# Router products with stationary router columns, and expert outputs handled by halves of the width

## The diff under test

The router's columns become the stationary operand and the 256 tokens the moving one. The 8 blocks of the width are dealt to 2 column groups of 64 (layer 0) or 4 of 32 (layers 1 and 2), each of which accumulates in its own partitions; ScalarE copies the sums out of PSUM, and a product with a 0/1 matrix adds the groups and turns the result to one token per partition. That matrix is made once by VectorE from the identity. In the mixtures the down product makes the first half of the width of each load before the second, the first half is signalled by itself, and the high part, scatter and final addition go by halves.

```diff
...
+    c.router_part = sig("router_products", [(m, k) for m, in ml for k in range(KD)])
+    c.router_in = sig("router_products_in", ml)
...
-    c.out_high, c.out_low, c.scattered = sig("slots_out_high", halves), sig("slots_out_low", halves), sig("slots_scattered", each)
+    c.first_half = sig("slots_out_first_half", each)
+    c.out_high, c.out_low, c.scattered = (sig(f"slots_{n}", halves) for n in ("out_high", "out_low", "scattered"))
...
@@ -970,6 +974,8 @@
     vector_scale(c, ("memory", 1), memory_rows(c, 1), c.normed_memory)
 
     vec.wait_ge(c.rows_turned1, 1)
+    vec.tensor_reduce(c.select_one[:, :], c.ident.rearrange("p (g e) -> p e g", g=2), AX.X, ALU.add)
+    vec.tensor_reduce(c.select_two[:, :], c.ident.rearrange("p (g e) -> p e g", g=4), AX.X, ALU.add)
     vec.tensor_copy(c.channel[:, :], c.psum[:, 4, 0:c.n_rows])
     vec.tensor_copy(c.taps_b[:, :], c.psum[:, 4, 128:128 + TAPS_B * CA]).then_inc(c.channel_in, 1)
     vec.wait_ge(c.channel_in, 1)
@@ -1101,13 +1108,31 @@
     r.most = sb("moe0_most", [P, 2], stack)
 
 
-def tensor_route(c, b, name, at, n):
-    tensor_wait_columns(c, name)
-    for t in range(TT):
-        for k in range(KD):
-            last = mm(c, c.psum[:, b, t * n:(t + 1) * n], c.cols[:, k, t * P:(t + 1) * P],
-                      c.route_w[:, k, at:at + n], k == 0, k == KD - 1)
+
+ROUTER = {0: (0, 64, 5)}
+ROUTER.update({l: (GROUPS + E1, 32, 0) for l in range(1, L2 + 1)})
+
+
+def tensor_route(c, m, part, select, b, n):
+
+    pe = c.pe
+    at, width, bank = ROUTER[m]
+    groups = P // width
+    tensor_wait_columns(c, ("ffn", m))
+    for k in range(KD):
+        g = k % groups
+        mm(c, c.psum[g * width:(g + 1) * width, bank, 0:T], c.route_w[:, k, at:at + width], c.cols[:, k, :],
+           k < groups, k >= KD - groups).then_inc(*c.router_part.next(m, k))
+    pe.wait_ge(*c.router_in.of(m))
+    for t in range(TT):
+        last = mm(c, c.psum[:, b, t * n:(t + 1) * n], part[:, t * P:(t + 1) * P], select)
     return last
+
+
+def scalar_route(c, m, part):
+    for k in range(KD):
+        c.act.wait_ge(*c.router_part.of(m, k))
+    c.act.activation(part[:, :], c.psum[:, ROUTER[m][2], 0:T], ACT.Copy).then_inc(*c.router_in.next(m))
 
 
 def tensor_positions(c, m, E, chosen):
@@ -1132,7 +1157,7 @@
 def tensor_route_one(c):
     r = c.r1
     c.pe.wait_ge(*c.small_loaded)
-    tensor_route(c, 4, ("ffn", 0), 0, GROUPS + E1).then_inc(c.logits, 1)
+    tensor_route(c, 0, r.part, c.select_one[:, 0:GROUPS + E1], 4, GROUPS + E1).then_inc(c.logits, 1)
     tensor_warm(c, 0, 16)
     tensor_positions(c, 0, E1, r.chosen)
     mm(c, c.psum[:, 6, 0:E1], c.ones, r.chosen[:, 0, :], True, False)
@@ -1141,6 +1166,7 @@
 
 def scalar_route_one(c):
     r = c.r1
+    scalar_route(c, 0, r.part)
     c.act.wait_ge(c.logits_in, 1)
     c.act.activation(r.ge[:, :, 0:GROUPS], r.les[:, :, 0:GROUPS], ACT.Exp).then_inc(c.group_exp, 1)
     scalar_keep_rows(c, 0, 0)
@@ -1302,15 +1328,21 @@
     return product
 
 
-def tensor_narrow(c, s):
-    def product(e, f, w):
-        r = rows_of(s, e)
+def tensor_down(c, s, q):
+
+    batch = side_by_side(q, s.per)
+    for load in range(2):
+        rows = [tensor_load(c, c.weights.first("down", s.m, e, load)) for e in batch]
         for half in range(2):
-            last = mm(c, c.psum[r, DOWN[half], :], s.hiddenT[:, f, r], w[:, half * 512:(half + 1) * 512],
-                      f == 0, f == KF - 1)
-        return last
-
-    return product
+            cs = slice(half * 512, (half + 1) * 512)
+            for j in range(len(rows[0])):
+                for e, (k, w) in zip(batch, [r[j] for r in rows]):
+                    r, f = rows_of(s, e), load * len(rows[0]) + k
+                    last = mm(c, c.psum[r, DOWN[half], :], s.hiddenT[:, f, r], w[:, cs], f == 0, f == KF - 1)
+                    if half == 1 and j == len(rows[0]) - 1:
+                        last.then_inc(c.used, 1)
+            if half == 0 and load == 1:
+                last.then_inc(*c.first_half.next(s.m, q))
 
 
 def tensor_pick(c, s, q):
@@ -1324,13 +1356,14 @@
 
 
 def tensor_scatter(c, s, q):
-    for t in range(TT):
-        pT = s.pickT[:, q % 2, t * P:(t + 1) * P]
-        for half in range(2):
-            o, cs = c.psum[:, OUT[2 * t + half], :], slice(half * 512, (half + 1) * 512)
+    for half in range(2):
+        cs = slice(half * 512, (half + 1) * 512)
+        c.pe.wait_ge(*c.out_low.of(s.m, q, half))
+        for t in range(TT):
+            o, pT = c.psum[:, OUT[2 * t + half], :], s.pickT[:, q % 2, t * P:(t + 1) * P]
             mm(c, o, pT, s.y_high[:, cs], q == 0, False)
             last = mm(c, o, pT, s.y_low[:, cs], False, q == s.n - 1)
-    last.then_inc(*c.scattered.next(s.m, q))
+        last.then_inc(*c.scattered.next(s.m, q, half))
 
 
 def tensor_experts(c, s):
@@ -1345,7 +1378,6 @@
                 pe.wait_ge(*c.pick_kept.of(m, q - 1))
             tensor_halves(c, s, "gate", q, tensor_wide(c, s, GATE, q))
         if q >= 2:
-            pe.wait_ge(*c.out_low.of(m, q - 2, 1))
             tensor_scatter(c, s, q - 2)
         if q + 1 < n:
             tensor_gather(c, s, q + 1)
@@ -1358,7 +1390,7 @@
             tensor_pick(c, s, q)
         if 1 <= q <= n:
             pe.wait_ge(*c.slots_in.of(m, gathered, 1))
-            tensor_halves(c, s, "down", q - 1, tensor_narrow(c, s))
+            tensor_down(c, s, q - 1)
         if q < n:
             pe.wait_ge(*c.hidden_in.of(m, q))
             for f in range(KF):
@@ -1412,7 +1444,7 @@
                               ALU.mult).then_inc(*c.hidden_in.next(m, q))
             vec.wait_ge(*c.picks.of(m, q))
             if q >= 2:
-                vec.wait_ge(*c.scattered.of(m, q - 2))
+                vec.wait_ge(*c.scattered.of(m, q - 2, 1))
             vec.tensor_copy(s.pickT[:, q % 2], c.psum[:, PICKED, 0:T])
             for i in range(s.per):
                 r = rows_of(s, i)
@@ -1422,23 +1454,26 @@
             vector_build_pick(c, s, q + 2)
     if m == 0:
         vector_scale(c, ("memory", 2), memory_rows(c, 2), c.normed_memory)
-    vec.wait_ge(*c.scattered.of(m, n - 1))
-    for t in range(TT):
-        for half in range(2):
-            cs = slice(half * 512, (half + 1) * 512)
+    for half in range(2):
+        vec.wait_ge(*c.scattered.of(m, n - 1, half))
+        cs = slice(half * 512, (half + 1) * 512)
+        for t in range(TT):
             last = vec.tensor_tensor(c.x[:, t, cs], c.x[:, t, cs], c.psum[:, OUT[2 * t + half], :], ALU.add)
-        last.then_inc(*c.x_added.next("moe", m, t))
+            if half == 1:
+                last.then_inc(*c.x_added.next("moe", m, t))
 
 
 def scalar_experts(c, s):
     act, m, n = c.act, s.m, s.n
     for q in range(n + 2):
         if q >= 2:
-            act.wait_ge(*half_done(c, s, "down", q - 2))
+            act.wait_ge(*c.first_half.of(m, q - 2))
             act.wait_ge(*c.pick_kept.of(m, q - 2))
             if q >= 3:
-                act.wait_ge(*c.scattered.of(m, q - 3))
+                act.wait_ge(*c.scattered.of(m, q - 3, 1))
             for half in range(2):
+                if half == 1:
+                    act.wait_ge(*half_done(c, s, "down", q - 2))
                 act.activation(s.y_high[:, half * 512:(half + 1) * 512], c.psum[:, DOWN[half], :], ACT.Copy,
                                scale=s.slot_w[:, q % 2, 0:1]).then_inc(*c.out_high.next(m, q - 2, half))
         if 1 <= q <= n:
...
 def tensor_route_two(c, r):
     pe, l = c.pe, r.l
-    tensor_route(c, 4, ("ffn", l), GROUPS + E1 + (l - 1) * E2, E2).then_inc(*c.logits2.next(l))
+    tensor_route(c, l, r.part, c.select_two[:, (l - 1) * E2:l * E2], 4, E2).then_inc(*c.logits2.next(l))
...
 def scalar_route_two(c, r):
+    scalar_route(c, r.l, r.part)
     c.act.wait_ge(*c.rstd.of(("ffn", r.l)))
```

More of the change, by code:

```diff
@@ L310, in program @@
     c.route_w = sb("route_weights", [P, KD, N_ROUTE])
+    c.select_one, c.select_two = sb("select_router_one", [P, 64]), sb("select_routers", [P, 32])
     c.route_bias = sb("route_bias", [P, GROUPS + E1])
@@ L1084, in route_one_memory @@
     c.r1 = r
+    r.part = sb("route_products", [P, T], stack)
     r.lg = sb("route_logits", [P, TT, GROUPS + E1], stack)
@@ L2502, in route_two_memory @@
     r.l = l
+    r.part = sb(f"r{l}_products", [P, T], stack)
     r.aff = sb(f"r{l}_affinity", [P, TT, E2], stack)
```

## The program it belongs to

```python
# layer 0: 4 group columns and 32 expert columns decide the experts of each token
p_group = softmax(t @ w_route_group + b_route_group)
g_idx = argmax(p_group)
le_sel = (t @ w_route_expert + b_route_expert).reshape(-1, 4, 8)[g_idx]
top_v, top_i = top_k(softmax(le_sel), 2)
for e in range(32):
    act = silu(t @ w1[e]) * (t @ w3[e])
    out = out + combine[:, e:e + 1] * (act @ w2[e])

# layers 1 and 2: 16 columns; each expert takes 32 tokens
affinity = softmax(h @ w_router)
gate, idx = top_k(swapaxes(affinity, 1, 2), 32)
y = (silu(x_in @ w_gate) * (x_in @ w_up)) @ w_down * gate     # x_in = h[idx]
out = zeros.at[idx].add(y)
```

## The kernel as it stood

| what | before |
|---|---|
| time, median of 3 (range) | 1472.53 us (1463.01 to 1472.82) |
| profiled execution: time, span | 1464.8 us, 1463.5 us |
| mean granted TensorE clock, share of full speed | 0.94 |
| TensorE products, weight loads (busy) | 1255.1 us (86%), 683.5 us (47%) |
| VectorE, ScalarE, GpSimd (busy) | 386.3, 212.5, 65.5 us |
| DMA | 462.63 MB, mean 316 GB/s |
| DMA in the first expert stage, 200 to 600 us | 421 GB/s, TensorE 99.55 to 100 us of each 100 us |
| DMA in the last expert stage, 1262 to 1440 us | 419 GB/s, TensorE 112.70 us of 178 us, granted clock 0.85 |

### Profiler output for the unedited kernel

How to read it: one execution, slowest core, us unless ns; L and a number is a source line. 1 busy time by engine, 2 the same in 40 slices (tenths; PEclk the granted TensorE clock), 3 DMA queues, 4 the chain that set the end, 5 groups by cost and what they waited for, 6 DMA issues and landing times.

```text
span 1463.5 us, 15999 instructions
## 1 busy us (share of the span) xinstructions
PE 1255.1 (86%) x6660; PEld 683.5 (47%) x6660; DVE 386.3 (26%) x979; ACT 212.5 (15%) x467; POOL 65.5 (4%) x119
## 2 busy tenths in 40 slices
PE   6999899999999999989999887656699988956554
PEld 5886644454454454364666542212246565412111
DVE  1791411111111111122733421000046333210002
ACT  3022200100100100121431300000015222000001
POOL 0000000000000000001320100000013110000000
PEclk9999999999999999989999997887799998988877
DMA  8953589999999999996404379999992235799994
GB/s 273 393 202 123 199 356 421 421 421 421 421 422 421 421 421 421 418 380 221 142 30 144 109 302 421 422 421 421 407 390 91 65 108 201 326 421 420 422 422 186
DMA packets 89350, 462.63 MB, mean 316 GB/s; under 512 B 13578, under 2 KB 15804, under 8 KB 39612
## 3 DMA queue, kind: packets, MB, share of 16 engines
q1 hardware_dynamic: 88988, 460.52, 78.6%
q10 hardware_dynamic: 288, 1.05, 0.2%
HBM read 460.49 MB, written 1.05 MB: 315 GB/s over the span
## 4 chain that ended last, share of the span: by engine, by line
PE 37%; issue 33%; DMA 20%; DVE 5%; ACT 2%; SPq 2%; POOL 1%; ACTq 0%; POOLq 0%; DVEq 0%
PE psum L612 35%; DMA weight_ring<-w_gate 7%; DMA weight_ring<-w_down 7%; DMA weight_ring<-w_up 3%; DMA moe_spare_slot<-w_down 2%; SPq L548 2%; PE psum L1738 1%; ACT columns L742 1%; PE psum L692 1%; POOL l_head_stats L2269 0%; ACT normed_rows L2193 0%; ACTq L1599 0%; DVE columns L750 0%; DVE r_affinityT L2562 0%; DVE residual L1429 0%
## 5 line engine op out<-in xcount | busy, mean ns | idle before, releaser
L612 PE MATMUL psum<-weight_ring,moe_slots 128*32 128x512 f32 (+1 forms) x1728 | 311.2, 650 | 57.4 <-DMA weight_ring<-w_gate 33.2
L612 PEld LDWEIGHTS psum<-weight_ring,moe_slots 128*32 128x32 f32 (+1 forms) x1728 | 92.8, 131 | 241.8 <-issue 236.7
L612 PE MATMUL psum<-weight_ring,moe_hiddenT 128*64 128x512 f32 (+1 forms) x768 | 164.5, 712 | 48.0 <-DMA weight_ring<-w_down 39.8
L612 PE MATMUL psum<-weight_ring,columns 128*128 128x512 f32 (+2 forms) x416 | 150.8, 521 | 2.8 <-ACT columns L742 2.8
L612 PE MATMUL psum<-columns,weight_ring 128*128 128x256 f32 x576 | 127.8, 383 | 7.4 <-ACT columns L742 7.4
L612 PEld LDWEIGHTS psum<-columns,weight_ring 128*128 128x128 f32 x576 | 110.1, 192 | 23.7 <-ACT columns L742 8.6
L612 PEld LDWEIGHTS psum<-weight_ring,moe_hiddenT 128*64 128x64 f32 (+1 forms) x768 | 52.9, 139 | 138.9 <-issue 138.7
L1442 ACT ACTIVATE moe_out_high<-psum,moe_slot_weight 128x512 fp32r<-128x512 f32 x48 | 30.3, 683 | 563.5 <-PE psum L612 563.5
L612 PEld LDWEIGHTS psum<-weight_ring,columns 128*128 128x128 f32 x416 | 76.1, 193 | 72.3 <-issue 67.2
L1399 DVE SCALAR_TENSOR_TENSOR moe_out_low<-psum,moe_slot_weight,moe_out_high 128x512 fp32r<-128x512 f32 x48 | 33.8, 746 | 256.2 <-ACT moe_out_high L1442 256.2
L1383 DVE TENSOR_TENSOR moe_slots<-psum,width_gains 128x512 f32<-128x512 f32 x48 | 33.2, 691 | 250.6 <-PE psum L612 250.6
(11 more groups left out here) (274 smaller groups left out, 1273.1 us busy)
## 6 DMA issues: line engine op xcount, KB each, us to landing
weight_ring<-w SPq DMA_DIRECT2D x156, 1024.0 KB, 19.8
weight_ring<-w_up SPq DMA_DIRECT2D x59, 1024.0 KB, 19.4
weight_ring<-w_gate SPq DMA_DIRECT2D x53, 1024.0 KB, 26.1
weight_ring<-w_down SPq DMA_DIRECT2D x44, 1024.0 KB, 26.6
weight_ring<-w_in SPq DMA_DIRECT2D x18, 1024.0 KB, 14.3
columns<-w SPq DMA_DIRECT2D x9, 1024.0 KB, 17.8
squares<-w SPq DMA_DIRECT2D x9, 1024.0 KB, 20.0
memory_keys_values<-w SPq DMA_DIRECT2D x9, 1024.0 KB, 19.4
```

Source lines behind the costliest of these rows:

```text
L612: return c.pe.matmul(o, lhsT, rhs, start=start, stop=stop)
```

## On the chip

The edit saved 1.3% of the run time.

| what | before | after |
|---|---|---|
| time, median of four (range) | 1471.45 us (1463.01 to 1472.82) | 1448.5 us (1447.97 to 1455.24) |
| profiled execution, span | 1463.5 us | 1447.2 us |
| mean granted clock | 0.94 | 0.937 |

The ratio of the times is 0.9866, 95% interval 0.9819 to 0.9914. Of the median before that is 19.7 us less, between 12.7 and 26.6 us; the two medians themselves lie 23.0 us apart, the two profiled executions 16.3 us.

The account below looks back on a forecast made before the run. Routing was taken to lie on the path, with the weight stream stalled on a full ring. Savings of 3.9 + 3.5 + 3 + 2.4, about 13 us of 1472.5 us, led to 1458 us, range 1446 to 1470 us.

Parts of the forecast that it names:

- a time within 1%: Whole kernel: time within 1% of before, chance 0.53, against 0.40 for faster by over 1% and 0.07 for slower.
- The ends: Ends of the three mixtures: early first half hides split and two additions, starts scatter earlier; saves 2.4, about 3, 3.5 us.
- The scatter: End of the last mixture: a 3.5 us step in series after the split, to start about 2 us earlier.
- The routers: Routing before each mixture: 3.72 us falls to 3.0 us once and 2.1 us twice, together 3.9 us saved.
- nothing else runs on TensorE until the experts are chosen: Routing in each mixture: it lies on the path, so its savings of 3.9 us together count.
- Inside the stages nothing should move: Within the mixtures, before their ends: no change, since scatters come a gate product after their inputs.
- The way to a slower kernel, loss of the two-abreast overlap: First-stage down passes: new order doubles 7.14 us in 16 steps, about 1587 us; given little; slower by over 1%: 0.07.

## Afterwards

### Why the prediction was right, and which terms were off

The forecast was 1458 us, 1446 to 1470 us, from a sum of about 13 us (1472.5 less 13 is 1459.5, so the forecast lies a little below its own sum). Measured were 1448.5 us, and 19.7 us less by the ratio, with 12.7 to 26.6 us as its interval. The sign and the mechanism held; the measured gain is larger than the sum. The likeliest outcome by the forecast's own chances, a time within 1%, did not come: it was 1.3% less.

**The main cause** is the order of work at the ends of the three mixtures, with the router second. With the halves alone the kernel took 0.9938 (0.9909 to 0.9968) of the time before, 9.1 us less; with the router alone 0.9951 (0.9927 to 0.9975), 7.2 us less; with both 0.9866. The two add up to 16.3 us, within the interval of the whole. The medians do not settle which is larger, the traces do: from the last down pass to the last addition of the third mixture the four kernels with the old ends took 6.96 to 8.50 us, and the three with the whole halves 4.17 to 4.19 us; in the second mixture, up to the first new column, it was 7.55 to 9.04 us against 5.02 to 5.06 us, and the first mixture, from its first gate pass to the columns after it, went from 455.85 to 457.39 us down to 452.86 to 452.89 us. That is 8.2 to 12.9 us for the halves, whatever clock each trace met. For the router, its start to the first gate pass summed over the mixtures is 63.9 us in the mean of three traces with the old one and 59.1 us in the mean of four with the new one, 4.9 us less before rounding.

- *The ends, forecast at 3.5 us for the third mixture, 3 us for the second, 2.4 us for the first: right at equal clock.* With 12 idle products ahead of the last down weights of the second and third mixture, in the kernel before and in the changed one, these passes ran at full clock in both; then the ends were 2.8, 2.6 and 3.0 us shorter, 8.4 us where 8.9 us were forecast. Both halves of the idea work: with the old order of the passes, but the scatter and the additions still split, the three places lost 1.2, 1.2 and 2.3 us again.
- *What the sum left out: the clock behind a wait.* In the two profiled executions the later ends fell by 5.2 and 5.7 us (from the first gate pass on), 5.5 us more than at equal clock. Of that, 1.5 and 1.6 us are the last down passes themselves, 6.43 and 6.52 us before, 4.92 and 4.93 us after; most of the rest is the scatter. The passes' part is not the new order: with the halves alone the third mixture's took 6.28 us, and in the kernel before with the idle products 3.68 us. TensorE had waited 5.6 to 6.3 us for weights, the passes start at the half level (1.2 GHz), and where the clock comes back differs from run to run. So this part of the gain was the luck of these two executions. The Trainium skill, "TensorE: Matmul & The Clock Gate", section "What's actually happening", says that the throttle is the default state, that activity releases it and that the moment depends on where the first matmul lands; the 4.92 to 6.52 us of the same passes agree.
- *The scatter was priced at 3.5 us as if that were its cost.* That was its price at the granted clock of 0.55. Behind its wait of 2.3 to 2.4 us the old scatter ran at half speed in four of the eight later ends traced with it, in 3.50 to 3.62 us, against 2.13 or 2.14 us in the other four. With that wait gone it ran at full clock in all six later ends of three traces. That the wait is the reason is not shown: with the old order of the passes a wait of 1.7 us was left, and the scatter ran at full clock there too, in two ends.
- *The routers, forecast to save 0.7, 1.6 and 1.6 us: right for the choice of the experts, but the first saving was lost again.* The passes cost 1.95 us two abreast and 1.07 us four abreast, forecast 1.8 and 0.9 us, and the work on the first pick matrix began 0.54, 1.89 and 1.50 us earlier in the profiled pair. The Trainium skill, "TensorEngine Tiling (Array Packing)", section "Theoretical Speedup", gives up to 2 and up to 4 times for these two widths; the step from 1.95 to 1.07 us agrees nearly with its ratio. Part of the saving is clock as well: a low stretch of the clock began in or right behind the old router in all nine places traced; with 128 columns in each of its passes, where none did, that work began 13.95, 12.21 and 12.20 us after the router's start, against 13.37, 10.89 and 11.01 us with the new router alone, 3.1 us in all where 3.9 us were forecast; to the first gate pass it is 2.8 us in place of 4.9 us. The forecast also said that nothing else runs on TensorE until the experts are chosen; idle products do, and in the first mixture the gain was taken back behind them. TensorE ended them earlier, waited 1.50 us for the choice, and the gather then ran at a clock of 0.70 and took 5.35 us, where it had run at 1.00 and taken 3.81 us, so that the first gate pass came 20.38 us after the router's start instead of 19.38 us. The windows of the gather (length, busy time and count of TensorE, its weight loads, VectorE, ScalarE and GpSimd, then granted clock, DMA share, GB/s), before and then after:

```profile
177.20:182.70 5.50, 3.91 (x34) 3.75 (x36) 2.20 (x9) 0.00 (x0) 0.00 (x0) 1.00 0.23 97
```

```profile
177.20:182.70 5.50, 5.35 (x32) 5.19 (x32) 0.73 (x2) 0.00 (x0) 0.00 (x0) 0.70 0.12 49
```

- *"Inside the stages nothing should move": right where the weights set the pace.* From the first gate pass to the last down passes the second mixture took 196.47 us before and 196.72 us after, the third 193.91 and 193.96 us; TensorE waits for weights there. In the first mixture, where TensorE has no slack, something did move: 32 down passes take 7.09 us in the new order and 7.14 us in the old, in every step, and by the 14th of its 16 scatters that is 0.8 us (417.21 and 416.45 us after the first gate pass), part of the 3.0 us above.
- *The way to a slower kernel, loss of the two-abreast overlap: did not come.* The same 7.14 and 7.09 us show it.

The profiled pair is accounted for: of the 16.3 us between the two spans, 3.0 us are the first mixture, 5.2 and 5.7 us the later ends and 2.1 us the three routers. What stays open is the measured time: 11.2 us of terms at equal clock (8.4 and 2.8 us) stand against the ratio's 19.7 us. About 5.5 us of the profiled pair are the clock at the later ends; what the clock makes up in the other runs, the intervals are too wide to say.

### What to carry to other kernels

Where a pipeline's last step drains in series (product, split, scatter, addition), make the product finish one part of its output early and let each later step go by that part: the drain of the last mixture fell from 7.0 to 8.5 us in four traces down to 4.2 us in each of three. Before a row prices a step, read the granted clock in its window: the scatter's 3.5 us were 2.1 us at full clock, and another execution of the same step may meet another clock. A gain ahead of a fixed chain on another engine can turn into idle time of TensorE, and the next product may pay for it in clock: in the five traces in which TensorE waited 1.5 us for the first choice the gather took 5.29 to 5.44 us, in the three without that wait 3.81 us. In those three the clock had fallen earlier, in or right at the end of the router, so the traces do not tell the wait from that.

### What the hardware showed that was not expected

TensorE was busy by the profile and yet clocked down here: in the old router, 32 passes with full weight loads and 36 columns each (16 in the later layers), the engine was busy for 6.30 of 6.30 us in one trace and the granted clock was 0.56. All nine such routers had a low stretch beginning in them or within 0.4 us behind them; three of the same routers with 128 columns per pass had none.

The spread of the times goes with this. The kernels with that router spread widely: 25 runs of the kernel before over 16.2 us (1459.67 to 1475.84), ten runs of the halves with the old router over 14.7 us, ten with the idle products over 14.1 us. The others spread less: ten runs of the new router with the old ends over 4.3 us, ten of the new router with the old order of the passes over 7.2 us, four each of the whole change without and with the idle products over 7.3 and 4.1 us, and ten of the old router with 128 columns over 7.6 us. VectorE began the first pick 13.91, 15.54 and 17.12 us after the router's start in the three traces with the old router and 13.37 or 13.38 us after it in all four with the new one. That the low stretches in the router make the spread is likely but not shown: only one run of each kernel was traced.
